# A hybrid decoder trunk on one core: the second slab pair of three kinds of stage turn, four tiles in halves and four at full width

## The chip, the cores and the metric

The kernel runs on one NeuronCore of a Trainium2 chip. The metric is the device time of one execution in microseconds, as the median of several runs; smaller is better.

## The reference, cut to what matters

The trunk has a sequence of 512 tokens and a width of 1024, in float32. Every sub-layer normalises the trunk x over its 1024 features, scales and shifts the result (that is h), multiplies it with large weights and adds a gated result to x:

```python
h = modulate(rmsnorm(x, norm_w), shift, scale)
x = x + FFN_HALF * gate[:, None, :] * swiglu(h, w_gu, w_down)      # four feed-forward sub-layers, 1024 -> 2816 -> 1024
x = x + gm[:, None, :] * mamba2_mixer(h, ...)                       # one state-space mixer
x = x + gm[:, None, :] * swa_sink_attention(h, k_band, v_band, ...) # one windowed attention; h @ w_q makes the queries
```

Between them stands one small projection for the shared keys and values. So the order of stages is feed-forward 0, state-space, feed-forward 1, keys and values, feed-forward 2, queries and attention, feed-forward 3.

## The kernel before, in words

**Layout.** The trunk is kept transposed: 8 tiles of 128 features by 512 tokens. All the large weights come as a stream of slabs of 128 x 1024 (eight 128 x 128 tiles, one for each feature tile k of h). A ring of RING = 4 slots holds them in three forms: `raw` as loaded by SP, `w_hi_sb` (ScalarE's rounded copy, `prep_hi`, L225) and `w_lo_sb` (VectorE's remainder, `prep_lo`, L231). The normalised h is also split, into `h_hi` and `h_lo`. One tile product is three matmuls into the same PSUM bank, `product3` (L237): hi times hi (L239), hi times lo (L240), lo times hi (L241).

**Order and semaphores.** Every engine's program is written out by hand. PE waits for `w_lo` before a slab and counts `slab_used` up when its last tile has been used; ScalarE's `prep_hi` of the slab four places later waits for that count, then VectorE's `prep_lo`, then SP's load.

**Turns between stages.** A new stage needs h of the whole feature width, so all of x has to be final, and the mean square over features has to be known. To keep PE supplied, the 512 tokens are cut into two halves of 256 (`half`, L257). The last output tile of a stage is made half by half (`last_tile_tensor`, L544), and the norm of the first half of the tokens runs while PE works on the second half. `turn_over_scalar` (L494) and `turn_over_vector` (L514) hold the work of the two other engines: `norm_vector` (L390) and `norm_scalar` (L412) for half 0, with ScalarE's and VectorE's preparation of slabs between, then rstd of half 1 and the norm of half 1. VectorE takes two operations per tile and half: the scaled tile (L404) and, after ScalarE's `h_hi` (L417), `h_lo` (L397), each of which counts `h_lo_ready` up.

On PE the first four slabs of the stage, as two pairs, are used half by half by `use_pair_half` (L278). It goes over the eight tiles k; for each it waits, if it is given `ready`, for `h_lo` tile k of this half, and then makes six matmuls of 256 columns (two slabs, three each). The statistics of half 1 (`stat_tensor`, L360) are put at k = 6 of the first pair's half 0. The order is: pair 0 half 0 (with `ready`), pair 1 half 0, pair 0 half 1 (with `ready`), pair 1 half 1. Pair 0 writes banks 0 and 1, pair 1 banks 2 and 3. Below, a "block" is one such call, 48 matmuls in eight tiles of six.

This turn stands in four places: feed-forward 1 and 3 (`ffn_tensor`, L717 to L723, with `first` and `halved`), the state-space stage (`ssm_tensor`, L884 to L899) and the queries (`att_tensor`, L1610 to L1613). Feed-forward 0 begins with `first_quad`, feed-forward 2 and the keys and values have other beginnings. In the state-space stage `steps_half` (24 small products for the time steps, 256 columns each) stands after pair 1 half 0 and again after pair 0 half 1, and `turn_steps` puts four small transposes (L896) ahead of tile k = 2 of pair 1 half 1. They wait for ScalarE (`soft_act`), and VectorE's softplus chain (L1248 to L1265) waits for them. PE's sums of the decays (L907, in the next slab, at its k = 4) wait for that chain. In the query stage `first_scores` puts the scores of attention unit 0 ahead of k = 4 and those of unit 1 ahead of k = 7 of pair 1 half 1 (L1519); unit 1 waits until VectorE has masked unit 0 out of the banks (L1732).

After the turn the stages go on with `use_pair` or `use_slab`, at the full 512 columns.

Of the kernel before, what the change touches and what calls it, by code (L numbers as in the profile page):

```python
# [25 lines left out]
P = 128  # L26
# [67 lines left out]
def trunk(nc, w_stream, w_mod, w_first, w_dt, x_in, c_in, c_32_in, cols_in, ssm_cols_in, ssm_rows_in, att_rows_in, out):  # L94
    ctx = ExitStack()
    with ctx:
        def sem(name):
            return ctx.enter_context(nc.semaphore(name))

        def sb(stack, name, shape, dt=F32):  # L100
            return stack.enter_context(nc.sbuf_tensor(name, shape, dt))
# [13 lines left out]
        h_hi = sb(ctx, "h_hi", [P, DT, T], F32R)  # L115
        h_lo = sb(ctx, "h_lo", [P, DT, T], F32R)
        raw = sb(ctx, "raw", [P, RING, SLAB])
        w_hi_sb = sb(ctx, "w_hi_sb", [P, RING, SLAB], F32R)
        w_lo_sb = sb(ctx, "w_lo_sb", [P, RING, SLAB], F32R)
# [69 lines left out]
        bank = [ctx.enter_context(nc.psum_tensor(f"bank{i}", [P, T], F32)) for i in range(8)]  # L189
# [3 lines left out]
        w_hi, w_lo, slab_used = sem("w_hi"), sem("w_lo"), sem("slab_used")  # L193
# [43 lines left out]
        def product3(ps, s_hi, s_lo, m_hi, m_lo, start, stop):  # L237

            nc.tensor.matmul(ps, s_hi, m_hi, start=start, stop=False)  # L239
            nc.tensor.matmul(ps, s_hi, m_lo, start=False, stop=False)  # L240
            return nc.tensor.matmul(ps, s_lo, m_hi, start=False, stop=stop)  # L241
# [15 lines left out]
        half = (slice(0, T // 2), slice(T // 2, T))  # L257
# [17 lines left out]
        def rs_before(st):  # L275
            return 4 * st - 2 if st else 0

        def use_pair_half(pe, b4, l, banks, m_hi, m_lo, hf, ready=None, stat=None):  # L278
            for k in range(8):
                if k == 6 and stat is not None:  # L280
                    stat_tensor(pe, stat, 1)
                if ready is not None:
                    ready(8 * hf + k)
                w = slice(k * P, (k + 1) * P)
                for q in range(2):
                    s = l + q
                    if k == 0:
                        pe.wait_ge(w_lo, 4 * b4 + s + 1)
                    mm = product3(banks[q][:, half[hf]], w_hi_sb[:, s, w], w_lo_sb[:, s, w],
                                  m_hi[:, k, half[hf]], m_lo[:, k, half[hf]], k == 0, k == 7)  # L290
                    if k == 7 and hf == 1:
                        mm.then_inc(slab_used, 1)

        def use_pair(pe, b4, l, banks, m_hi, m_lo, ready=None):


            for k in range(8):
                if ready is not None:
                    ready(k)
                w = slice(k * P, (k + 1) * P)  # L300
                for q in range(2):
                    s = (l + q) % RING
                    if k == 0:
                        pe.wait_ge(w_lo, 4 * b4 + l + q + 1)
                    mm = product3(banks[q][:, :], w_hi_sb[:, s, w], w_lo_sb[:, s, w], m_hi[:, k, :], m_lo[:, k, :],
                                  k == 0, k == 7)
                    if k == 7:
                        mm.then_inc(slab_used, 1)
# [51 lines left out]
        def stat_tensor(pe, st, hf):  # L360
            pe.wait_ge(ss_step, ss_before(st + 1))
            if hf == 1:
                pe.wait_ge(rs_step, rs_before(st) + 1)
            nc.tensor.matmul(bank[6][:, half[hf]], ones[:, :], sumsq[:, half[hf]], start=True, stop=False)
            pe.wait_ge(sq_ready, ONE + x_before(st) + last_half(st, hf))
            if st == PAIR:
                nc.tensor.matmul(bank[6][:, half[hf]], ones[:, :], c_row[:, half[hf]], start=False, stop=False)
            nc.tensor.matmul(bank[6][:, half[hf]], ones[:, :], tmp[:, 0, half[hf]], start=False,
                             stop=True).then_inc(stat_done, 1)
# [256 lines left out]
        def ffn_turns(eng, mod0, turn, halved):  # L626

            turns = FT // 2
            if mod0 is None:
                if halved:  # L630
                    turn(0, None, 0, True)
                with eng.Fori(int(halved), turns) as i:
                    turn(i, None, 0)
            elif halved:
                turn(0, None, 0, True)
                with eng.Fori(0, MOD_GU) as v:
                    for part in range(2):
                        turn(2 * v + (part + 1), mod0 + v, part)
            else:
                with eng.Fori(0, MOD_GU) as v:  # L640
                    for part in range(2):
                        turn(2 * v + part, mod0 + v, part)
                turn(turns - 1, None, 0)
# [65 lines left out]
        def ffn_tensor(pe, k, n0, hs, st, mod0=None, halved=False):  # L709
            def turn(i, v, part, first=False):  # L710
                b4 = n0 // 4 + i
                ready = lambda j: pe.wait_ge(h_lo_ready, h_before[hs] + j + 1)
                if first and k == 0:
                    first_quad(pe)
                    pe.wait_ge(a_ready, ONE + 1)
                    return
                if first:  # L717
                    for hf in range(2):
                        for u in range(2):
                            use_pair_half(pe, b4, 2 * u, bank[2 * u:2 * u + 2], h_hi, h_lo, hf,  # L720
                                          ready if u == 0 else None, st - 1 if hf == u == 0 else None)
                    pe.wait_ge(a_ready, ONE + FT * k + 1)
                    return  # L723
                for u in range(2):

                    use_pair(pe, b4, 2 * u, bank[2 * u:2 * u + 2], h_hi, h_lo, ready if u == 0 and not halved else None)
            ffn_turns(pe, mod0, turn, halved)
            project_tensor(pe, n0 + GU_SLABS, FT, DOWN_SPJ, a_hi, a_lo,
                           lambda f: pe.wait_ge(a_lo_ready, ONE + FT * k + f + 1), st, 3)
# [143 lines left out]
        def ssm_tensor(pe):  # L873
            n4 = S_IN // 4
# [7 lines left out]
            ready = lambda j: pe.wait_ge(h_lo_ready, h_before[1] + j + 1)  # L882

            use_pair_half(pe, n4, 0, bank[0:2], h_hi, h_lo, 0, ready, 1)  # L884
            use_pair_half(pe, n4, 2, bank[2:4], h_hi, h_lo, 0)
            pe.wait_ge(wdt_split, 2)
            steps_half(0)
            use_pair_half(pe, n4, 0, bank[0:2], h_hi, h_lo, 1, ready)
            steps_half(1).then_inc(dtp_done, 1)

            def turn_steps(f):
                if f == 8 + 2:
                    pe.wait_ge(soft_act, 1)
                    pe.wait_ge(ssm_consts, 6)
                    for c in range(NCH):
                        mm = nc.tensor.transpose(bank[5][:, c * HEADS:(c + 1) * HEADS], rstd[0:HEADS, chunk[c]],  # L896
                                                 ident[0:HEADS, 0:HEADS])
                    mm.then_inc(dtp_done, 1)
            use_pair_half(pe, n4, 2, bank[2:4], h_hi, h_lo, 1, turn_steps)  # L899

# [93 lines left out]
            for k0, k1 in ((0, 6), (6, 8)):  # L996
                for j in range(2):
                    pe.wait_ge(w_lo, S_OUT + 4 + j + 1)
                    for k in range(k0, k1):
                        w = slice(k * P, (k + 1) * P)  # L1000
                        pe.wait_ge(y_lo_ready, ONE + 8 + k + 1)
                        mm = product3(out_bank(j), w_hi_sb[:, (S_OUT + 4 + j) % RING, w], w_lo_sb[:, (S_OUT + 4 + j) % RING, w],
                                      y_hi[:, 8 + k, :], y_lo[:, 8 + k, :], False, k == 7)
# [11 lines left out]
        def out_bank(j):  # L1015
            return bank[(0, 1, 7, 4)[j] if j < 4 else j % 2][:, :]
# [486 lines left out]
        def att_tensor(pe):  # L1503
            n4 = S_Q // 4
            ready = lambda j: pe.wait_ge(h_lo_ready, h_before[5] + j + 1)
# [95 lines left out]

            LATE = (4, 5, 0, 1, 2, 3)

            def first_scores(f):
                if f == 8 + 4:
                    scores(0)
                if f == 8 + 7:
                    scores(1)

            use_pair_half(pe, n4, 0, bank[0:2], h_hi, h_lo, 0, ready, 4)  # L1610
            use_pair_half(pe, n4, 2, bank[2:4], h_hi, h_lo, 0)
            use_pair_half(pe, n4, 0, bank[0:2], h_hi, h_lo, 1, ready)
            use_pair_half(pe, n4, 2, bank[2:4], h_hi, h_lo, 1, first_scores)  # L1613
            query_steps(4, 0, 4)
            scores(2)
            query_steps(4, 4, 8)
# [16 lines left out]
            for hf in range(2):  # L1633
                for j in (DT - 2, DT - 1):
# [6 lines left out]
                    for k in range(8):  # L1641
                        w = slice(k * P, (k + 1) * P)
                        s = (S_O + j) % RING
                        mm = product3(ps, w_hi_sb[:, s, w], w_lo_sb[:, s, w], o_hi[:, k, half[hf]], o_lo[:, k, half[hf]],
                                      k == 0, k == 7)
# [517 lines left out]
```

## Time and profile before

| | us |
|---|---|
| median of 3 runs | 2087.6 |
| lowest, highest | 2087.15, 2088.01 |
| span of the profiled execution, first to last instruction | 2086.5 |
| PE busy in it | 2070.2 |
| VectorE busy | 1162.2 |
| ScalarE busy | 839.9 |

The profile is one execution. The span is what the rows below can be added up against; the median of the runs lies 1.1 us above it. Matmuls are pipelined, so the duration that a row gives for one matmul is its latency and not its price: the price of one is the time from its start to the start of the next.

### The profile page before, as it was taken

How to read it: one execution, taken by the hardware profiler on the slowest of the kernel's cores; microseconds unless marked ns; L12 is line 12 of the kernel's file. 1: busy time of each engine (PE TensorE's matmuls, PEld its weight loads, DVE VectorE, ACT ScalarE, POOL GpSimd, SP SyncE). 2: the span in 40 equal slices, each digit the busy share in tenths (PEclk: the TensorE clock that was granted, in tenths of full speed). 3: DMA queues.
4: the chain of work that ended last, by engine and by line, in shares of the span. 5: the costliest groups of instructions: out<-in, count | busy, mean ns of one | idle time of the engine just before them, and what ended most of it. 6: DMA issues, size and time to landing. Idle time of an engine off the chain costs nothing.

```text
span 2086.5 us, 28043 instructions
## 1 busy us (share of the span) xinstructions
PE 2070.2 (99%) x10606; PEld 1726.6 (83%) x10606; DVE 1162.2 (56%) x1811; ACT 839.9 (40%) x1307; POOL 5.1 (0%) x34
## 2 busy tenths in 40 slices
PE   9999999999999999999999999999999999999998
PEld 6888888987788888888888988888888788888887
DVE  6555566687877754555566653333237964333333
ACT  4233222467667744332222442223226854222222
POOL 0000000000000000000000000000000000000000
PEclk9999999999999999999999999999999999999999
DMA  8555576354444323455567532233332123332322
GB/s 334 184 188 201 201 246 231 129 139 132 117 134 133 108 80 112 153 190 201 198 225 259 168 100 87 95 101 106 96 111 61 52 65 97 101 101 93 109 91 71
DMA packets 83075, 291.90 MB, mean 140 GB/s; under 512 B 8880, under 2 KB 11824, under 8 KB 82352
## 3 DMA queue, kind: packets, MB, share of 16 engines
q1 hardware_dynamic: 82704, 290.62, 42.1%
q8 instruction: 57, 0.93, 0.2%
q14 instruction: 26, 0.21, 0.0%
q10 hardware_dynamic: 288, 0.13, 0.0%
HBM read 288.49 MB, written 2.23 MB: 139 GB/s over the span
## 4 chain that ended last, share of the span: by engine, by line
PE 92%; DVE 3%; ACT 2%; issue 1%; DMA 1%; SPq 0%; ACTq 0%; DVEq 0%
PE bank L239 29%; PE bank L240 29%; PE bank L241 29%; DVE tmp L404 1%; DMA raw<-w_stream 1%; PE bank L861 1%; PE bank L1519 1%; DVE w_lo_sb L234 1%; PE bank L1554 1%; PE bank L1534 1%; PE bank L870 1%; DVE h_lo L397 1%; ACT w_hi_sb L229 1%; PE bank L865 0%; DMA sums<-sums_rows 0%
## 5 line engine op out<-in xcount | busy, mean ns | idle before, releaser
L239 PE MATMUL bank<-h_hi,w_hi_sb 128*128 128x512 f32 (+1 forms) x1984 | 754.5, 380 | 3.2 <-DVE h_lo L468 1.2
L241 PE MATMUL bank<-h_hi,w_lo_sb 128*128 128x512 f32 (+1 forms) x1984 | 745.2, 376 | 0.0
L240 PE MATMUL bank<-h_lo,w_hi_sb 128*128 128x512 f32 (+1 forms) x1984 | 745.0, 376 | 0.0
L234 DVE TENSOR_TENSOR w_lo_sb<-raw,w_hi_sb 128x1024 fp32r<-128x1024 f32 x356 | 421.7, 1198 | 105.8 <-ACT w_hi_sb L229 101.7
L239 PEld LDWEIGHTS bank<-h_hi,w_hi_sb 128*128 128x128 f32 x1984 | 373.5, 188 | 76.9 <-issue 5.9
L241 PEld LDWEIGHTS bank<-h_hi,w_lo_sb 128*128 128x128 f32 x1984 | 373.3, 188 | 68.3
L240 PEld LDWEIGHTS bank<-h_lo,w_hi_sb 128*128 128x128 f32 x1984 | 373.6, 188 | 65.6 <-issue 0.2
L229 ACT ACTIVATE w_hi_sb<-raw 128x1024 fp32r<-128x1024 f32 x356 | 354.0, 1028 | 69.3 <-PE bank L241 66.0
L783 DVE TENSOR_TENSOR tmp<-tmp,bank 128x512 f32<-128x512 f32 x88 | 60.5, 688 | 413.5 <-ACT tmp L743 209.1
L239 PE MATMUL bank<-a_hi,w_hi_sb 128*128 128x512 f32 (+1 forms) x792 | 290.1, 366 | 0.0
L241 PE MATMUL bank<-a_hi,w_lo_sb 128*128 128x512 f32 (+1 forms) x792 | 289.4, 365 | 0.0
L240 PE MATMUL bank<-a_lo,w_hi_sb 128*128 128x512 f32 (+1 forms) x792 | 289.4, 365 | 0.0
L743 ACT ACTIVATE tmp<-bank 128x512 f32<-128x512 f32 x88 | 52.6, 598 | 551.2 <-PE bank L241 551.2
L321 DVE SCALAR_TENSOR_TENSOR mod_raw<-mod_raw,c_row 128x1024 f32<-128x1024 f32 x144 | 175.7, 1220 | 28.9 <-DMA mod_raw<-w_mod 27.8
L239 PEld LDWEIGHTS bank<-a_hi,w_hi_sb 128*128 128x128 f32 x792 | 149.4, 189 | 24.3
L240 PEld LDWEIGHTS bank<-a_lo,w_hi_sb 128*128 128x128 f32 x792 | 149.4, 189 | 24.2
L241 PEld LDWEIGHTS bank<-a_hi,w_lo_sb 128*128 128x128 f32 x792 | 149.4, 189 | 24.0
L338 ACT ACTIVATE tmp<-x_trunk 128x512 f32<-128x512 f32 x35 | 22.2, 633 | 298.3 <-DVE x_trunk L616 261.1
L786 DVE TENSOR_TENSOR a_lo<-tmp,a_hi 128x512 f32 (+1 forms) x88 | 61.0, 693 | 81.7 <-ACT a_hi L745 81.7
L616 DVE SCALAR_TENSOR_TENSOR x_trunk<-bank,gate_col,x_trunk 128x512 f32<-128x512 f32 x28 | 21.0, 750 | 129.8 <-PE bank L241 129.8
L745 ACT ACTIVATE a_hi<-tmp 128x512 f32 (+1 forms) x88 | 55.6, 632 | 90.8 <-DVE tmp L783 90.8
L404 DVE SCALAR_TENSOR_TENSOR tmp<-x_trunk,scale_col,rstd 128x256 f32<-128x256 f32 (+1 forms) x88 | 44.2, 512 | 26.4 <-issue 16.2
(229 smaller groups left out, 1651.7 us busy)
## 6 DMA issues: line engine op xcount, KB each, us to landing
raw<-w_stream SPq DMA_DIRECT2D x356, 512.0 KB, 4.1
mod_raw<-w_mod SPq DMA_DIRECT2D x144, 512.0 KB, 4.7
sums<-sums_rows SPq DMA_DIRECT2D x7, 1024.0 KB, 8.8
decays<-decay_rows SPq DMA_DIRECT2D x8, 768.0 KB, 4.1
first_mod<-w_mod SPq DMA_DIRECT2D x10, 512.0 KB, 15.4
first_mod<-w_first SPq DMA_DIRECT2D x3, 1024.0 KB, 19.0
x_trunk<-x_in SPq DMA_DIRECT2D x2, 1024.0 KB, 6.1
trunk_out<-x_trunk SPq DMA_DIRECT2D x2, 512.0 KB, 2.8
```

Source lines behind the costliest of these rows:

```text
L229: nc.scalar.activation(w_hi_sb[:, s, 0:width], raw[:, s, 0:width], ACT.Copy).then_inc(w_hi, 1)
L234: nc.vector.tensor_tensor(w_lo_sb[:, s, 0:width], raw[:, s, 0:width], w_hi_sb[:, s, 0:width], ALU.subtract).then_inc(w_lo, 1)
L239: nc.tensor.matmul(ps, s_hi, m_hi, start=start, stop=False)
L240: nc.tensor.matmul(ps, s_hi, m_lo, start=False, stop=False)
L241: return nc.tensor.matmul(ps, s_lo, m_hi, start=False, stop=stop)
L321: nc.vector.scalar_tensor_tensor(w, w, 1.0, c_row[:, :], ALU.mult, ALU.mult, accum_out=to).then_inc(mod_step, 1)
L338: nc.scalar.activation(tmp[:, 0, :], x[:, j, :], ACT.Square).then_inc(sq_ready, 1)
L404: nc.vector.scalar_tensor_tensor(norm_tile(j, hf), x[:, j, at], scale_col[:, j:j + 1], rstd[:, at], ALU.mult, ALU.mult).then_inc(t_ready, 1)
L743: nc.scalar.activation(tmp[:, 0, :], bank[2 * u][:, :], ACT.Silu).then_inc(silu_done, 1)
L745: nc.scalar.activation(a_hi[:, f, :], tmp[:, 1, :], ACT.Copy).then_inc(a_hi_ready, 1)
L783: nc.vector.tensor_tensor(tmp[:, 1, :], tmp[:, 0, :], bank[2 * u + 1][:, :], ALU.mult).then_inc(a_ready, 1)
L786: nc.vector.tensor_tensor(a_lo[:, f, :], tmp[:, 1, :], a_hi[:, f, :], ALU.subtract).then_inc(a_lo_ready, 1)
```

## The change

`use_pair_half` gets a number of tiles, `k1`. Pair 1 uses only tiles 0 to 3 in halves, and a new function, `use_pair_rest`, then makes tiles 4 to 7 at the full 512 columns, for both slabs, behind the four half tiles of half 1. The first matmul of half 1 is no longer marked as the start of an accumulation where `k1` is 4, since both halves of the bank are then still open. `slab_used` of pair 1 is counted up in the new function, and the small steps of the state-space stage and the scores of the query stage move to other tiles (k = 5, and k = 5 and 7, of the full-width ones). VectorE's, ScalarE's, SP's and POOL's programs aren't touched.

```diff
-        def use_pair_half(pe, b4, l, banks, m_hi, m_lo, hf, ready=None, stat=None):
-            for k in range(8):
+        def use_pair_half(pe, b4, l, banks, m_hi, m_lo, hf, ready=None, stat=None, k1=8):
+
+            for k in range(k1):
...
-                                  m_hi[:, k, half[hf]], m_lo[:, k, half[hf]], k == 0, k == 7)
+                                  m_hi[:, k, half[hf]], m_lo[:, k, half[hf]], k == 0 and (hf == 0 or k1 == 8), k == 7)
...
+        SPLIT = 4
+
+        def use_pair_rest(pe, l, banks, m_hi, m_lo, between=None):
+            for k in range(SPLIT, 8):
+                if between is not None:
+                    between(k)
+                w = slice(k * P, (k + 1) * P)
+                for q in range(2):
+                    mm = product3(banks[q][:, :], w_hi_sb[:, l + q, w], w_lo_sb[:, l + q, w], m_hi[:, k, :], m_lo[:, k, :],
+                                  False, k == 7)
+                    if k == 7:
                         mm.then_inc(slab_used, 1)
...
                     for hf in range(2):
-                        for u in range(2):
-                            use_pair_half(pe, b4, 2 * u, bank[2 * u:2 * u + 2], h_hi, h_lo, hf,
-                                          ready if u == 0 else None, st - 1 if hf == u == 0 else None)
+                        use_pair_half(pe, b4, 0, bank[0:2], h_hi, h_lo, hf, ready, None if hf else st - 1)
+                        use_pair_half(pe, b4, 2, bank[2:4], h_hi, h_lo, hf, k1=SPLIT)
+                    use_pair_rest(pe, 2, bank[2:4], h_hi, h_lo)
...
-            use_pair_half(pe, n4, 2, bank[2:4], h_hi, h_lo, 0)
+            use_pair_half(pe, n4, 2, bank[2:4], h_hi, h_lo, 0, k1=SPLIT)
             pe.wait_ge(wdt_split, 2)
             steps_half(0)
             use_pair_half(pe, n4, 0, bank[0:2], h_hi, h_lo, 1, ready)
             steps_half(1).then_inc(dtp_done, 1)
 
-            def turn_steps(f):
-                if f == 8 + 2:
+            def turn_steps(k):
+                if k == 5:
...
-            use_pair_half(pe, n4, 2, bank[2:4], h_hi, h_lo, 1, turn_steps)
+            use_pair_half(pe, n4, 2, bank[2:4], h_hi, h_lo, 1, k1=SPLIT)
+            use_pair_rest(pe, 2, bank[2:4], h_hi, h_lo, turn_steps)
...
-            def first_scores(f):
-                if f == 8 + 4:
+            def first_scores(k):
+                if k == 5:
                     scores(0)
-                if f == 8 + 7:
+                if k == 7:
                     scores(1)
 
             use_pair_half(pe, n4, 0, bank[0:2], h_hi, h_lo, 0, ready, 4)
-            use_pair_half(pe, n4, 2, bank[2:4], h_hi, h_lo, 0)
+            use_pair_half(pe, n4, 2, bank[2:4], h_hi, h_lo, 0, k1=SPLIT)
             use_pair_half(pe, n4, 0, bank[0:2], h_hi, h_lo, 1, ready)
-            use_pair_half(pe, n4, 2, bank[2:4], h_hi, h_lo, 1, first_scores)
+            use_pair_half(pe, n4, 2, bank[2:4], h_hi, h_lo, 1, k1=SPLIT)
+            use_pair_rest(pe, 2, bank[2:4], h_hi, h_lo, first_scores)
```

## Rows read from the trace of the kernel before

**Rows 1.** The page: PE's busy time, and its granted clock in 40 slices.

```profile
PE 2070.2 (99%) x10606; PEld 1726.6 (83%) x10606; DVE 1162.2 (56%) x1811; ACT 839.9 (40%) x1307; POOL 5.1 (0%) x34
...
PEclk9999999999999999999999999999999999999999
```

**Rows 2.** Waits of PE, longest first: waiter, releaser, us in total, times, longest.

```profile
PE bank L239 <- DVE w_lo_sb L234: 1.2, 3, 0.5
...
PE bank L239 <- DVE h_lo L397: 0.6, 3, 0.2
```

**Rows 3.** Timeline, PE, feed-forward 1: start us, us, engine, line, operation, count.

```profile
831.61 0.28 PE L239 MATMUL bank<-h_hi,w_hi_sb 128*128 128x256 f32 x1
...
840.25 0.28 PE L239 MATMUL bank<-h_hi,w_hi_sb 128*128 128x256 f32 x1
...
846.01 0.40 PE L239 MATMUL bank<-h_hi,w_hi_sb 128*128 128x512 f32 x1
...
867.80 0.39 PE L239 MATMUL bank<-h_hi,w_hi_sb 128*128 128x512 f32 x1
```

**Rows 4.** Timeline, PE, in the turns of state-space, queries and feed-forward 3.

```profile
401.43 0.28 PE L239 MATMUL bank<-h_hi,w_hi_sb 128*128 128x256 f32 x1
...
407.05 0.28 PE L239 MATMUL bank<-h_hi,w_hi_sb 128*128 128x256 f32 x1
...
1581.37 0.28 PE L239 MATMUL bank<-h_hi,w_hi_sb 128*128 128x256 f32 x1
...
1723.07 0.28 PE L239 MATMUL bank<-h_hi,w_hi_sb 128*128 128x256 f32 x1
```

**Rows 5.** Timeline, DVE: `h_lo` of half 1 in the four turns.

```profile
401.53 0.48 DVE L397 SCALAR_TENSOR_TENSOR h_lo<-tmp,mod,h_hi 128x256 fp32r<-128x256 f32 x1 [0.18 <-ACT h_hi L417]
...
832.12 0.48 DVE L397 SCALAR_TENSOR_TENSOR h_lo<-tmp,mod,h_hi 128x256 fp32r<-128x256 f32 x1 [0.18 <-ACT h_hi L417]
...
837.54 0.48 DVE L397 SCALAR_TENSOR_TENSOR h_lo<-tmp,mod,h_hi 128x256 fp32r<-128x256 f32 x1 [0.18 <-ACT h_hi L417]
...
1581.97 0.47 DVE L397 SCALAR_TENSOR_TENSOR h_lo<-tmp,mod,h_hi 128x256 fp32r<-128x256 f32 x1
...
1587.38 0.48 DVE L397 SCALAR_TENSOR_TENSOR h_lo<-tmp,mod,h_hi 128x256 fp32r<-128x256 f32 x1 [0.18 <-ACT h_hi L417]
...
1723.56 0.48 DVE L397 SCALAR_TENSOR_TENSOR h_lo<-tmp,mod,h_hi 128x256 fp32r<-128x256 f32 x1 [0.18 <-ACT h_hi L417]
...
1728.98 0.48 DVE L397 SCALAR_TENSOR_TENSOR h_lo<-tmp,mod,h_hi 128x256 fp32r<-128x256 f32 x1 [0.18 <-ACT h_hi L417]
```

**Rows 6.** Timeline, PE and DVE, feed-forward 3, pair 0 half 0, tiles 2 to 4.

```profile
1713.40 0.39 PE L239 MATMUL bank<-h_hi,w_hi_sb 128*128 128x256 f32 x1 [0.16 <-DVE h_lo L397]
...
1714.22 0.36 PE L239 MATMUL bank<-h_hi,w_hi_sb 128*128 128x256 f32 x1
...
1715.38 0.39 PE L239 MATMUL bank<-h_hi,w_hi_sb 128*128 128x256 f32 x1 [0.21 <-DVE h_lo L397]
...
1713.66 0.48 DVE L397 SCALAR_TENSOR_TENSOR h_lo<-tmp,mod,h_hi 128x256 fp32r<-128x256 f32 x1
...
1714.85 0.48 DVE L397 SCALAR_TENSOR_TENSOR h_lo<-tmp,mod,h_hi 128x256 fp32r<-128x256 f32 x1
```

**Rows 7.** Timeline, PE and DVE, state-space: transposes, end of the softplus chain, sums of decays.

```profile
417.07 0.43 PE L896 MATMUL bank<-ident,rstd 32*128 32x32 f32 x4
...
423.97 0.29 DVE L1265 SCALAR_TENSOR_TENSOR a_tok<-dt_tok,ssm_rows 128x128 f32<-128x128 f32 x1
...
424.60 0.27 PE L907 MATMUL bank<-a_tok,after 128*128 128x128 f32 x1
```

**Rows 8.** Timeline, PE and DVE, query stage: scores of units 0 and 1, masks of unit 0.

```profile
1592.98 0.93 PE L1519 MATMUL bank<-k_all,q_all 64*128 64x128 f32 x8
...
1596.18 1.13 PE L1519 MATMUL bank<-k_all,q_all 64*128 64x256 f32 x8
...
1594.01 1.02 DVE L1732 TENSOR_TENSOR probs<-bank,mask 128x384 f32<-128x384 f32 x2 [0.63 <-PE bank L1519]
```

More of the change, by code:

```diff
@@ L289, in use_pair_half @@
                     mm = product3(banks[q][:, half[hf]], w_hi_sb[:, s, w], w_lo_sb[:, s, w],
-                                  m_hi[:, k, half[hf]], m_lo[:, k, half[hf]], k == 0, k == 7)
+                                  m_hi[:, k, half[hf]], m_lo[:, k, half[hf]], k == 0 and (hf == 0 or k1 == 8), k == 7)
                     if k == 7 and hf == 1:
+                        mm.then_inc(slab_used, 1)
+        SPLIT = 4
[8 more added lines that the diff above has]
+                    if k == 7:
                         mm.then_inc(slab_used, 1)
```

## The prediction

> **What bounds the kernel now.** I read the page first. PE is busy for 2070.2 of 2086.5 us, and its granted clock is at the upper of its two levels (2.4 GHz) in all 40 slices [rows 1], so only PE's own time and PE's waits count. The list of PE's waits comes next: the waits for `w_lo` in the whole execution come to 1.2 us, those for `h_lo` in the turns to 0.6 us [rows 2]. PE therefore hardly waits, and a change in the turns can win only by fewer or cheaper matmuls, and loses whatever new wait it makes. Last I read the timeline of the four turns, where the start of one matmul to the start of the next is what it costs PE. Two questions are open: what a matmul of 256 columns costs against one of 512, and how early h of the second half is ready against the moment when PE asks for it.
>
> **Term 1: halves made whole.** In each of the four turns pair 1 loses 48 matmuls of 256 columns (tiles 4 to 7, two slabs, three matmuls, two halves) and gets 24 of 512. From 831.61 to 840.25 us there are 72 of 256 columns (pair 1's last four tiles of half 0 and pair 0's whole half 1): 8.64 / 72 = 0.1200 us each. From 846.01 to 867.80 there are 96 of 512 columns: 21.79 / 96 = 0.2270 us [rows 3]. Two halves for one whole saves 0.2400 - 0.2270 = 0.0130 us; 24 per turn is 0.31 us, and over four turns **-1.25 us**. The 24 fewer weight loads of a turn lie beside the matmuls and are part of these spacings.
>
> The Trainium skill (TensorE: Matmul & The Clock Gate, section "Back-to-back issue gap") gives the gap of a warm matmul as its columns divided by 2.4 GHz plus 2.5 ns. By that, as an estimate, a pair of halves costs 218.3 ns and a whole one 215.8, so that four turns would save 0.24 us only; the trace disagrees, and the measured spacings decide.
>
> **Term 2: the cover that goes.** PE needs `h_lo` of half 1 when it begins pair 0 half 1. Before, pair 1 half 0 stands ahead of that with 48 matmuls, 5.76 us; after, with 24, so PE gets there 2.88 us earlier. That is the moment at which it begins tile 4 of pair 1 half 0 today. Nothing that makes h moves: the statistics of half 1 stay in pair 0 half 0, and the programs of ScalarE and VectorE are the same. So I compare that moment with the end of the first `h_lo` of half 1 (a row's start plus its duration):
>
> - feed-forward 1: PE at 831.61 [rows 3], `h_lo` at 832.12 + 0.48 = 832.60 [rows 5]: late by 0.99 us.
> - queries: 1581.37 [rows 4], 1581.97 + 0.47 = 1582.44 [rows 5]: late by 1.07.
> - feed-forward 3: 1723.07 [rows 4], 1723.56 + 0.48 = 1724.04 [rows 5]: late by 0.97.
> - state-space: here `steps_half(0)` stands between. From tile 4 at 401.43 to pair 0 half 1 at 407.05 are 5.62 us, of which 24 halves are 2.88, so the steps take 2.74 [rows 4]. PE would come at 404.17, and `h_lo` is there at 401.53 + 0.48 = 402.01 [rows 5]: 2.16 us of slack, no wait.
>
> Then PE runs behind VectorE. The eighth `h_lo` ends at 838.02, 5.42 us after the first, and the same 5.42 stands in the other two turns [rows 5], while PE asks for the eighth tile only 7 x 0.72 = 5.04 us after the first. So the last tile sets the end. How PE behaves when it is paced like this is seen in half 0 today: `h_lo` tile 4 ends at 1714.85 + 0.48 = 1715.33, PE begins at 1715.38, 0.05 later; a tile that follows a wait takes 1714.22 - 1713.40 = 0.82 us in place of 0.72 [rows 6]. Tile 3 shows the slack it then has: `h_lo` at 1714.14, PE at 1714.22. From there the eighth tile would start some 0.20 after its `h_lo` and take 0.72. I choose this middle course. PE ends pair 0 half 1 at (first `h_lo` + 5.42 + 0.20 + 0.72) where it would have ended, unstalled, at (its arrival + 5.76). The difference is the lateness plus 0.58: 1.57, 1.65 and 1.55 us, together **+4.77 us**.
>
> Bounds from both sides: at the least the eighth tile starts 0.05 after its `h_lo` and takes 0.72, lateness plus 0.43, together 4.32. At the most all eight tiles take 0.82 after a start 0.07 late, 6.63 in place of 5.76, lateness plus 0.87, together 5.64. Nothing below zero is possible here, since the matmuls of pair 0 stay the same.
>
> **What moves at no cost, and what covers it.** (a) State-space: the four transposes move from tile 2 of pair 1 half 1 to tile 5 of the full-width ones. PE passes `steps_half(1)` 2.88 us earlier, then makes 24 halves and 6 wholes (4.24 us) where it made 12 halves (1.44), so they come at 417.07 - 2.88 + 2.80 = 416.99. ScalarE's copy has been started 2.88 us earlier and doesn't hold them. VectorE's chain behind them ends 423.97 + 0.29 - 417.07 = 7.19 us after them; PE's sums of decays came 424.60 - 417.07 = 7.53 us after them. Between the two stand now 18 wholes (4.09) where 36 halves stood (4.32), so they come 7.30 after them [rows 7]. That leaves 0.11 us; without it a wait of some tenths, no more. (b) Queries: the scores move to tiles 5 and 7. Unit 1 needs the masks of unit 0, which end at 1594.01 + 1.02 = 1595.03, 2.05 us after PE begins unit 0's scores; PE came back after 3.20 us and comes now after 0.9 + 2.7, about 3.7 [rows 8]. No wait. (c) Pair 1's slabs are released at the turn's end as before; pair 0's are released some 1.3 us earlier, and the next pair in these slots is asked for after 24 halves and 24 wholes (8.3 us) in place of 5.8. ScalarE and VectorE get more time, but PE doesn't wait there now, so that this brings nothing. SP's and POOL's queues have no step moved; SP's loads follow the same counts. (d) The other start mark on a matmul has no duration.
>
> **Sum.** -1.25 + 4.77 = +3.52 us; PE is the bound behind each turn and has no idle time there to give it back. The sum is a difference, so I add it to the median of the runs, 2087.6 (the profiled execution's span of 2086.5 would become 2090.0): **2091.1 us**, or +0.17%. About 0.2%, 4.2 us, is what a measurement of this kernel can tell from no change; by that bound my forecast is "within 0.2%", on the slow side. With the ends of term 2 it is 3.07 to 4.39 us.
>
> **Rivals.**
> - *The chase is dearer* (slower by over 0.2%). Place: pair 0 half 1 in the three turns. If PE doesn't get back to 0.72 per tile while it follows VectorE, each tile costs 0.82: +5.64 - 1.25 = +4.39, 2092.0 us. It decides from 1.81 us of stall per turn (5.42 in all). For it: 0.82 behind a wait in half 0; against: tile 3, whose `h_lo` was there 0.08 before it, shows no wait [rows 6]. A late softplus chain in (a) would add to it. Chance 0.16.
> - *A whole tile saves almost nothing.* If a whole matmul costs here what two halves do, +4.77, 2092.4 us. This is the direction of the skill's formula above, which gives +4.53. The spacings in this very kernel speak against it. Chance 0.04.
> - *No stall.* If PE doesn't wait at pair 0 half 1, because h comes earlier than today or because a later wait gives the time back, only term 1 is left: 2086.3 us, within 0.2%. For it: the change would make sense only so; against: the three rows of `h_lo`, and waits behind the turns that come to well under 1 us. Chance 0.13.
> - *Faster by over 0.2%.* The earlier release of pair 0's slabs would have to end waits for `w_lo`. Their sum and that for `h_lo` is 1.8 us [rows 2]; with term 1 that is 3.1 us, 2084.5, and still short of 4.2. Chance 0.04.
> - My forecast has the rest, 0.63.
>
> **Numbers.** Time 2091.1. The range leaves out the last two rivals (0.17). Its upper end is 2092.4 with the scatter of the runs, 2092.8. Its lower end is the case that one of the three turns doesn't stall, +1.9, 2089.5. Faster 0.04, within 0.2% 0.63 + 0.13 = 0.76, slower 0.16 + 0.04 = 0.20.
>
> **What the changed profile would show.** PE's list of waits has three new ones on `h_lo` L397 of about 1 us each, in feed-forward 1, queries and feed-forward 3, and none in state-space. The timeline has PE's first tile of pair 0 half 1 about 0.05 us behind the first `h_lo` of half 1, and the block ends 6.3 us after it. 24 matmuls of 512 columns in each turn are 0.227 us apart. Each of the three turns is 1.2 to 1.3 us longer, the state-space turn 0.3 us shorter. I am wrong if `h_lo` of half 1 ends earlier against pair 0 half 0 than today, if the block ends later than 6.5 us after the first `h_lo`, or if a later stage is shorter by a us or more.

## Result, and the profile after

The changed kernel takes 2091.61 us as the median of 20 runs (2090.51 to 2092.09), beside 2087.99 us for the kernel before, measured on the same chip (20 runs, 2086.93 to 2088.40). The ratio is 1.0017, with a 95% interval of 1.0011 to 1.0023: slower by 3.6 us, and within the 0.2% that the prediction named as its bound. The profiled execution has a span of 2089.9 us, 3.4 us more than before. That answers to rows 1 as follows (busy time and granted clock, from the page of the changed kernel):

```profile
PE 2072.2 (99%) x10510; PEld 1723.5 (82%) x10510; DVE 1161.9 (56%) x1811; ACT 840.5 (40%) x1307; POOL 5.1 (0%) x34
...
PEclk9999999999999999999999999999999999999999
```

PE has 96 matmuls fewer, as it should, and yet 2.0 us more of busy time, so busy time is no price here. About 1.0 of it comes from the turns: part of the stalls read below is no idle time but slower tiles, and these count as busy. The other 1.2 lies at the start of the program, which the change doesn't touch. There PE's granted clock stands at 0.50 from 19 to 22 us in this execution and at 1.00 in the profile before; PE is busy for longer and then has no wait for `h_lo` of feed-forward 0, which was 1.2 us before. It costs nothing: the state-space turn begins at 391.37 us, before at 391.40. In a slice of 52 us such a dip doesn't show in the PEclk row. The instruction counts of the other engines are the same.

Two lines of PE's list of waits answer to rows 2 (the rest of the list, 5.0 us here, lies at the two ends of the program and at the keys and values, and the only change in it is the wait at the start just named):

```profile
PE bank L239 <- DVE h_lo L411: 3.3, 6, 1.0
...
PE bank L239 <- DVE w_lo_sb L234: 1.2, 3, 0.5
```

The `h_lo` line is L397 before and L411 here. Its waits have grown from 3 to 6 and from 0.6 to 3.3 us, and the waits for slabs are what they were. The three new ones are the three turns' first tile of pair 0 half 1. The timeline, PE first and then VectorE's `h_lo` in the same three turns, answers to rows 3 to 5:

```profile
831.04 0.28 PE L241 MATMUL bank<-h_hi,w_lo_sb 128*128 128x256 f32 x1
832.20 0.38 PE L239 MATMUL bank<-h_hi,w_hi_sb 128*128 128x256 f32 x1 [0.89 <-DVE h_lo L411]
...
833.02 0.36 PE L239 MATMUL bank<-h_hi,w_hi_sb 128*128 128x256 f32 x1
...
833.81 0.37 PE L239 MATMUL bank<-h_hi,w_hi_sb 128*128 128x256 f32 x1
...
838.49 0.28 PE L239 MATMUL bank<-h_hi,w_hi_sb 128*128 128x256 f32 x1
...
841.37 0.40 PE L239 MATMUL bank<-h_hi,w_hi_sb 128*128 128x512 f32 x1
...
846.84 0.39 PE L239 MATMUL bank<-h_hi,w_hi_sb 128*128 128x512 f32 x1
...
1583.30 0.39 PE L239 MATMUL bank<-h_hi,w_hi_sb 128*128 128x256 f32 x1 [0.98 <-DVE h_lo L411]
...
1726.31 0.39 PE L239 MATMUL bank<-h_hi,w_hi_sb 128*128 128x256 f32 x1 [0.88 <-DVE h_lo L411]
...
831.66 0.48 DVE L411 SCALAR_TENSOR_TENSOR h_lo<-tmp,mod,h_hi 128x256 fp32r<-128x256 f32 x1 [0.18 <-ACT h_hi L431]
...
837.08 0.48 DVE L411 SCALAR_TENSOR_TENSOR h_lo<-tmp,mod,h_hi 128x256 fp32r<-128x256 f32 x1 [0.18 <-ACT h_hi L431]
...
1582.77 0.47 DVE L411 SCALAR_TENSOR_TENSOR h_lo<-tmp,mod,h_hi 128x256 fp32r<-128x256 f32 x1
...
1725.77 0.48 DVE L411 SCALAR_TENSOR_TENSOR h_lo<-tmp,mod,h_hi 128x256 fp32r<-128x256 f32 x1 [0.18 <-ACT h_hi L431]
```

Read it in feed-forward 1. The last matmul of pair 1's first half starts at 831.04, so PE could begin pair 0 half 1 at 831.16. The first `h_lo` ends at 831.66 + 0.48 = 832.14, and PE begins at 832.20. It then follows VectorE at 0.79 to 0.82 us a tile (832.20, 833.02, 833.81) and ends the block at 838.49. Without a wait the block would have ended at 831.16 + 5.76 = 836.92, so the stall is 1.57 us. Then come 24 halves, and 24 wholes in 846.84 - 841.37 = 5.47 us.

The same reading of all four turns, where "length" runs from the first matmul of the turn to the first one after it (us):

| turn | length before | length after | PE could begin pair 0 half 1 | began | block took | stall |
|---|---|---|---|---|---|---|
| state-space | 30.45 | 30.23 | 404.13 | 404.13 | as before | 0 |
| feed-forward 1 | 25.43 | 26.71 | 831.16 | 832.20 | 6.29 | 1.57 |
| queries | 26.70 | 28.15 | 1582.16 | 1583.30 | 6.28 | 1.66 |
| feed-forward 3 | 25.83 | 27.09 | 1725.27 | 1726.31 | 6.28 | 1.56 |

The turns are together 3.8 us longer and the span 3.4; the rest of the program differs by 0.4 us only. The query turn is 1.45 us longer, more than the 1.2 to 1.3 that the prediction named; the two others lie in it.

### The profile page after: what moved, and what is told of

It reads as the page before. It is cut to its first block, busy times and chain, and to the rows that moved or that the text cites. A ratio compares the mean times of both kernels' runs of the same rounds, so it can differ in the third digit from the quotient of the medians.

```text
span 2089.9 us, 27851 instructions
## 1 busy us (share of the span) xinstructions
PE 2072.2 (99%) x10510; PEld 1723.5 (82%) x10510; DVE 1161.9 (56%) x1811; ACT 840.5 (40%) x1307; POOL 5.1 (0%) x34
## 4 chain that ended last, share of the span: by engine, by line
PE 94%; DVE 3%; ACT 2%; issue 1%; ACTq 0%; DVEq 0%; POOL 0%; POOLq 0%
PE bank L239 30%; PE bank L240 29%; PE bank L241 29%; DVE tmp L418 1%; PE bank L875 1%; PE bank L1534 1%; PE bank L884 1%; PE bank L665 1%; PE bank L1569 1%; PE bank L1549 1%; DVE h_lo L411 1%; ACT w_hi_sb L229 1%; PE bank L879 1%; ACT L391 0%; PE bank L866 0%
## 5 line engine op out<-in xcount | busy, mean ns | idle before, releaser
L239 PEld LDWEIGHTS bank<-h_hi,w_hi_sb 128*128 128x128 f32 x1952 | 367.0, 188 | 80.4 <-issue 5.9
L241 PEld LDWEIGHTS bank<-h_hi,w_lo_sb 128*128 128x128 f32 x1952 | 367.0, 188 | 69.5
L240 PEld LDWEIGHTS bank<-h_lo,w_hi_sb 128*128 128x128 f32 x1952 | 367.3, 188 | 67.0 <-issue 0.2
```

## Experiments

The theory: the loss is cover that was taken away, in three turns, and the whole tiles by themselves gain. The main rival: the full-width rest costs by itself, for instance because both slabs are released at its end, or because both halves of a bank stay open. Where a ratio stands below, it is against the kernel before on the same chip; its interval is about 0.1% (2 us) each way. A span is that of one execution, and the executions of one kernel scatter by up to three us, so the finer differences rest on the lengths of the turns: where nothing was changed in a turn they agree within 0.02 us from trace to trace. All turn lengths are read as in the table above.

**1. Work put into the gap (filler).** The strongest test: more work, and no more time.

```diff
+        def filler(pe):
+            for n in range(12):
+                nc.tensor.matmul(bank[7][:, half[0]], w_hi_sb[:, 2, 0:P], h_hi[:, 0, half[0]], start=True, stop=True)
...
                     for hf in range(2):
+                        if hf == 1:
+                            filler(pe)
                         use_pair_half(pe, b4, 0, bank[0:2], h_hi, h_lo, hf, ready, None if hf else st - 1)
...
             use_pair_half(pe, n4, 2, bank[2:4], h_hi, h_lo, 0, k1=SPLIT)
+            filler(pe)
             use_pair_half(pe, n4, 0, bank[0:2], h_hi, h_lo, 1, ready)
```

> The changed kernel with 12 further matmuls of 256 columns ahead of pair 0 half 1 in the three turns that stall; their product isn't used, and nothing that is used is left out. 4.3 us of work for PE. Theory (lost cover): they fill the stall, which falls from 1.57 to about 0 a turn, so the time stays within -0.5 to +0.3 us of the changed kernel. Rival (no stall, or another cause): the time rises by the whole 4.3 us over the changed kernel, +7.8 over the kernel before.

Measured: 2091.81 us, ratio 1.0018 (1.0008 to 1.0027), span 2090.1 us, 0.2 more than the changed kernel. Feed-forward 1, queries and feed-forward 3 take 26.70, 28.16 and 27.11 us, where the changed kernel takes 26.71, 28.15 and 27.09. The timeline of feed-forward 1, PE, at the end of the filler and the start of pair 0 half 1:

```profile
832.36 0.52 PE L299 MATMUL bank<-h_hi,w_hi_sb 128*128 128x256 f32 x3
832.72 0.28 PE L239 MATMUL bank<-h_hi,w_hi_sb 128*128 128x256 f32 x1
```

The filler (L299) runs straight into the block, with no wait between. 4.3 us of matmuls cost 0.2 us, less than the scatter of the runs, and nothing in the turns: the stall is idle time of PE, and the rival is out for these turns. It isn't filled perfectly, since the block still takes 5.88 to 5.99 us in place of 5.76; near its end PE catches up with VectorE.

**2. The turn with other cover, alone (ssm_only).**

```diff
-                        use_pair_half(pe, b4, 2, bank[2:4], h_hi, h_lo, hf, k1=SPLIT)
-                    use_pair_rest(pe, 2, bank[2:4], h_hi, h_lo)
+                        use_pair_half(pe, b4, 2, bank[2:4], h_hi, h_lo, hf)
...
-            use_pair_half(pe, n4, 2, bank[2:4], h_hi, h_lo, 1, k1=SPLIT)
-            use_pair_rest(pe, 2, bank[2:4], h_hi, h_lo, first_scores)
+            use_pair_half(pe, n4, 2, bank[2:4], h_hi, h_lo, 1, first_scores)
```

> Only the state-space turn has the split at four tiles; the other three are as before. Theory: 24 wholes for 48 halves save 0.31 us, and steps_half(0) covers the wait, so -0.3 us against the kernel before, too little to be told apart in the times but visible in the length of the turn. Rival (the rest itself costs): a quarter of +3.5, +0.9 us, in this turn.

Measured: 2087.78 us, ratio 0.9999 (0.9989 to 1.0008), span 2085.9. The state-space turn takes 30.23 us, 0.22 less than before; the three others 25.44, 26.71 and 25.83, within 0.01 us of before. So the split gains where the cover holds. The gain is 0.22 and not 0.31.

**3. Less and more of the split (split6, split3, split2).** The number of tiles in halves is changed, with the same edit in each:

```diff
-        def use_pair_rest(pe, l, banks, m_hi, m_lo, between=None):
-            for k in range(SPLIT, 8):
+        def use_pair_rest(pe, l, banks, m_hi, m_lo, between=None, k0=4):
+            for k in range(k0, 8):
...
-                        use_pair_half(pe, b4, 2, bank[2:4], h_hi, h_lo, hf, k1=SPLIT)
-                    use_pair_rest(pe, 2, bank[2:4], h_hi, h_lo)
+                        use_pair_half(pe, b4, 2, bank[2:4], h_hi, h_lo, hf, k1=6)
+                    use_pair_rest(pe, 2, bank[2:4], h_hi, h_lo, k0=6)
```

and likewise in the query turn (6, 3 or 2) and the state-space turn (6, 4 and 4). With six, the transposes and the scores of unit 0 move ahead of half tile 5 of half 1.

> Pair 1 keeps six tiles in halves in all four turns, two at full width. Theory (lost cover): PE comes to pair 0 half 1 only 1.44 us earlier than in the kernel before, so the first h_lo of half 1 (late by 0.97 to 1.07 us at four tiles) is there 0.4 us ahead and the last one about in time; stall 0 to 0.1 us a turn. 12 whole matmuls a turn in place of 24 halves save 0.16 us each turn. Time against the kernel before -0.6 to -0.3 us, no wait for h_lo L411 in pair 0 half 1. Rival (the full-width rest itself costs, by its late release of slabs or its accumulation over both halves): half as many whole tiles, half of the loss, +1.8 us. Second rival (the loss lies elsewhere in the program): no relation, about +3.5 us.

Measured: 2088.83 us, ratio 1.0005 (0.9995 to 1.0014), span 2086.6, 0.1 more than before. The three turns take 25.44, 26.84 and 25.82 us (before 25.43, 26.70, 25.83): no wait at the first tile, but the block takes 5.88 to 6.00 us, since its last tiles come at VectorE's pace, and that gives back the 0.16 that the wholes save. The big wait is gone as the theory has it. The interval alone would still allow the rival's +1.8 us; the turns don't, as they are as long as before. Against my -0.6 to -0.3, 0.5 us were lost behind the state-space turn: from its start to the start of feed-forward 1 are 429.6 us, before 429.2, though the turn itself is 0.1 shorter. I had put the transposes at half tile 5, which leaves VectorE's softplus chain of 7.2 us less time than it needs before PE wants its result. The trace has that wait, PE at the sums of the decays:

```profile
424.70 0.49 PE L921 MATMUL bank<-a_tok,after 128*128 128x128 f32 x2 [0.44 <-DVE a_tok L1279]
```

Neither the kernel before nor the changed one has it. It accounts for 0.44 of the 0.5 us; the transposes weren't put back by themselves.

> Three tiles in halves in the feed-forward and query turns, four in the state-space turn. Lateness 1.69 to 1.79 us, stall lateness plus 0.58, 6.9 us in all, less 1.5 for 114 whole matmuls: +5.4 us against the kernel before, if the granted clock stays at its upper level. With two tiles PE waited 2.3 us at a time and the clock fell in two of the three turns; if a wait of 1.7 us is enough for that, the turns are longer by a further us or more each.

Measured: 2094.29 us, ratio 1.0028 (1.0018 to 1.0039), +5.7 us, span 2092.3, +5.8 us, forecast +5.4. The turns take 27.35, 28.80 and 27.74 us, and PE waits up to 1.7 us at a time without the clock falling.

> Pair 1 has two tiles in halves and six at full width in the two feed-forward turns and the query turn; the state-space turn stays at four. Theory (lost cover): PE comes 1.44 us earlier still, lateness 2.41 to 2.51 us, stall lateness plus 0.58, 3.0 us in each of the three turns, 9.1 in all; 132 whole matmuls save 1.72 us; +7.4 us against the kernel before. Rival (the rest itself costs): in proportion to the whole tiles, 132 / 96 of +3.5, +4.8 us.

Measured: 2097.22 us, ratio 1.0045 (1.0031 to 1.0059), +9.2 us; the span is 2097.6, +11.1, where +7.4 was forecast and the rival had +4.8. The profiled execution is one of two at 2099.3 and 2099.4 us; the three others took 2096.4 to 2097.2, so what follows of the clock is read from one of the two longer executions, and how the others went no trace shows. Two waits of the timeline, PE, one in feed-forward 1 and one in the query stage:

```profile
832.72 0.58 PE L239 MATMUL bank<-h_hi,w_hi_sb 128*128 128x256 f32 x1 [2.32 <-DVE h_lo L409]
...
1587.25 0.39 PE L239 MATMUL bank<-h_hi,w_hi_sb 128*128 128x256 f32 x1 [2.41 <-DVE h_lo L409]
```

The first matmul behind the wait takes 0.58 us in feed-forward 1 and 0.39 in the query stage. The stretches of feed-forward 1 and of feed-forward 3 say why. Each line has the stretch, its length, the busy time and number of instructions of PE, of its weight loads, of VectorE, ScalarE and POOL, then PE's granted clock:

```profile
832.00:834.00 2.00, 1.28 (x6) 1.28 (x7) 1.82 (x6) 1.17 (x4) 0.00 (x0) 0.50 0.22 90
834.00:836.00 2.00, 2.00 (x11) 2.00 (x11) 2.00 (x6) 1.41 (x3) 0.00 (x0) 0.50 0.00 0
836.00:838.00 2.00, 2.00 (x11) 2.00 (x10) 1.82 (x5) 1.43 (x3) 0.00 (x0) 0.50 0.00 0
838.00:840.00 2.00, 2.00 (x16) 2.00 (x16) 0.08 (x1) 0.87 (x1) 0.00 (x0) 0.84 0.00 0
...
1733.00:1735.00 2.00, 2.00 (x11) 2.00 (x11) 2.00 (x7) 1.25 (x3) 0.00 (x0) 0.50 0.00 0
1735.00:1737.00 2.00, 2.00 (x14) 2.00 (x13) 1.75 (x5) 1.59 (x3) 0.00 (x0) 0.66 0.00 0
```

The granted clock stands at 0.50 (1.2 GHz) for almost seven microseconds in feed-forward 1, from 0.9 us before PE resumes, and for a good three in feed-forward 3, from 1.4 us after PE has resumed (its first matmul still takes 0.39 us). PE then makes 11 matmuls in 2 us where it makes 16 to 17, and pair 0 half 1 takes 8.44 and 7.40 us in place of 6.29. In the query stage PE waited just as long, the clock stayed at 1.00, and the block took 6.29. The two turns cost 2.15 + 1.11 = 3.3 us more; 7.4 + 3.3 = 10.7, beside 10.9 in the four turns and 11.1 in the span.

**4. As many whole tiles as the cover allows (fit).** The edit is that of experiment 3, with two tiles in halves in the state-space turn and six in the three others.

> As many whole tiles as the cover allows: six tiles in halves in the feed-forward and query turns, two in the state-space turn, where steps_half(0) covers. Theory: 36 whole matmuls save 0.47 us in the state-space turn, 12 save 0.16 in each other turn and are given back by restarts (0.16 in each, seen in split6); -0.5 us against the kernel before, and the state-space turn 0.2 us shorter than in the changed kernel. Rival (each whole tile costs): 72 of 96 whole matmuls, +2.6 us.

Measured: 2088.10 us, ratio 0.9998 (0.9989 to 1.0007), span 2086.2, 0.3 less than before. The state-space turn takes 30.06 us, 0.39 less than before and 0.17 less than in the changed kernel; the others 25.44, 26.83 and 25.82. The proportional rival's +2.6 us is outside the interval. But the best that this edit can do without an earlier h is lost in the measurement.

**5. The cover kept and the wait gone: h earlier (tab_before, tab_after).** What makes h of half 1 late? ScalarE's timeline of the changed kernel in feed-forward 3, from its last slab copies to the first `h_hi` of half 1:

```profile
1719.17 1.99 ACT L229 ACTIVATE w_hi_sb<-raw 128x1024 fp32r<-128x1024 f32 x2
1721.18 1.28 ACT L590 ACT_TABLE_LOAD   x1
1722.48 0.47 ACT L389 ACTIVATE rstd<-bank,eps 128x256 f32<-128x256 f32 x1
1722.97 1.28 ACT L391 ACT_TABLE_LOAD   x1
1724.26 0.42 ACT L391 ACTIVATE rstd<-rstd 128x256 f32<-128x256 f32 x1
1725.23 0.91 ACT L431 ACTIVATE h_hi<-tmp,mod 128x256 fp32r<-128x256 f32 x2 [0.55 <-DVE tmp L418]
```

Two table loads of 1.28 us, one ahead of Ln and one ahead of Exp, stand in this chain. The Trainium skill (ScalarE: Activation LUTs, section "Table sets: the hidden batching unit") says that a set with both functions exists, so that one load serves both. This case's traces agree: with that set, none of the 13 loads of 1.28 us that the changed kernel has at the Exp of its norms is left. The edit takes it, in the kernel before and in the changed one; Ln and Exp then come from another set of tables.

```diff
-            nc.scalar.preload_act_table_set("natural_log")
+            nc.scalar.preload_act_table_set("natural_log_exp_and_others")
...
                     prep_hi(act, n1 // 4, 3)
-                    log_tables()
...
-            log_tables()
             square_half(act, 6, 1)
```

> The kernel before with one table set for Ln and Exp (natural_log_exp_and_others) in place of two, and without the reload ahead of rstd of half 1 in the turns and at the end; two table loads of 1.28 us go from ScalarE's chain ahead of half 1 in each turn. It is the base for tab_after. Where the turns are covered anyway, h of half 1 coming 2.05 us earlier brings nothing; what it can gain is the small waits of pair 0 half 0 (about 1 us over all turns), one load of 1.28 us at the end of the program and up to 1.28 at its start: -3.6 to -2.3 us against the kernel before.

> The changed kernel with the same table set. rstd of half 1 is ready sooner, and VectorE begins its norm when its slab work ends, some 2.05 us earlier; PE then comes to pair 0 half 1 after the first h_lo (1.0 us of slack, 0.6 at the last tile). Theory (lost cover): no stall, and against tab_before only the cheaper whole tiles are left, -1.25 us; against the kernel before -4.8 to -3.5. Rival (the full-width rest costs, whatever the cover): +3.5 us against tab_before, about 0 against the kernel before.

Measured: tab_before 2082.60 us, ratio 0.9973 (0.9963 to 0.9983), span 2080.8; tab_after 2081.29 us, ratio 0.9966 (0.9954 to 0.9978), span 2079.6. ScalarE's timeline of tab_after at the same place, then PE's first tile of pair 0 half 1 and VectorE's first `h_lo` of that half:

```profile
1711.64 1.99 ACT L229 ACTIVATE w_hi_sb<-raw 128x1024 fp32r<-128x1024 f32 x2
1713.54 0.45 ACT L389 ACTIVATE rstd<-bank,eps 128x256 f32<-128x256 f32 x1
1714.03 0.42 ACT L391 ACTIVATE rstd<-rstd 128x256 f32<-128x256 f32 x1
1715.51 0.91 ACT L431 ACTIVATE h_hi<-tmp,mod 128x256 fp32r<-128x256 f32 x2 [1.07 <-DVE tmp L418]
...
1717.63 0.28 PE L241 MATMUL bank<-h_hi,w_lo_sb 128*128 128x256 f32 x1
1717.75 0.28 PE L239 MATMUL bank<-h_hi,w_hi_sb 128*128 128x256 f32 x1
...
1716.05 0.49 DVE L411 SCALAR_TENSOR_TENSOR h_lo<-tmp,mod,h_hi 128x256 fp32r<-128x256 f32 x1 [0.18 <-ACT h_hi L431]
```

The loads are gone, the first `h_lo` ends at 1716.54, and PE comes at 1717.75 without a pause; the block takes 5.76 us in all three turns. Now the same change to the matmuls that costs 3.6 us on top of the kernel before gains on top of tab_before: every turn is shorter, by 0.23, 0.30, 0.21 and 0.31 us (state-space, feed-forward 1, queries, feed-forward 3), 1.05 together, the span by 1.2 and the median by 1.3. The rival's +3.5 doesn't occur. The intervals of the two ratios overlap, but all six runs of tab_after (at most 2081.95 us) lie under all nine of tab_before (at least 2082.15), which were measured together, and the turns show where.

Tab_after is the fastest kernel of this study: 7.3 us under the kernel before, and, by the two ratios, 0.9966 and 1.0017, about 0.5% under the changed one. Tab_before did more than the -3.6 to -2.3 forecast: -6.0. I had counted pair 0 half 0, the start and the end. The end is 1.3 us shorter, but the state-space turn begins only 0.1 us sooner, though a wait of 2.8 us at the start falls to 1.5. In the trace, feed-forward 1's turn alone is 1.28 us shorter (24.15), because the wait for slab 3, which ScalarE also prepares sooner, went as well. PE's waits in tab_before have 0.2 us left for `w_lo`:

```profile
PE bank L239 <- DVE w_lo_sb L234: 0.2, 1, 0.2
```

Between the end of that turn and the start of the query turn lie another 1.6 us, a stretch that holds the keys and values, whose turn waited for `w_lo` too and which I had left out.

## Why the prediction was right

The forecast was 2091.1 us (+3.5); 2091.61 was measured, +3.6 against a base that was 0.4 us higher in that measurement. That the two differences agree to 0.1 us is in part luck: the turns cost 3.8 us, 0.25 more than forecast, the rest of the profiled execution was 0.4 shorter, and the runs of a kernel scatter by more than either. The mechanism is what held. Step by step:

- **What bounds** (PE alone, hardly any waits): right. Whatever the splits and the filler put into the turns or took out of them went through to the span, up to 0.4 us. The prediction read the clock from slices of 52 us, which hide a dip of a few microseconds, and passed over PE's other waits, 6.2 us in all; neither bears on the turns.
- **Term 2, the lost cover**: 4.77 forecast, 1.57 + 1.66 + 1.56 = 4.79 measured. The three parts, lateness, the pace of VectorE and the end 0.2 + 0.72 us behind the last `h_lo`, held one by one; the middle course between the bounds was right: the eighth tile of feed-forward 1 starts 0.2 us behind its `h_lo`, at 837.77, and takes 0.72.
- **Term 1, the whole tiles**: the right sign and mechanism, but over-sized. The prediction had 1.25 us; the turns without a stall (tab_after against tab_before) give 1.05, 0.30 to 0.31 in the feed-forward turns and 0.21 to 0.23 in the two turns where transposes or scores stand among the wholes. What takes the 0.1 there wasn't tried.
- **State-space covered by `steps_half(0)`**: right, 404.13 with no wait.
- **What moves at no cost**: right for the places that the change chose. The transposes come at 416.98 us, 416.99 was forecast, and VectorE's chain ends 0.15 us ahead of the sums that want it, 0.11 was forecast. Split6 shows how thin (a) is: with the transposes at another tile PE waits 0.44 us for that chain.
- **The rivals**: "the chase is dearer" (5.64) and "a whole tile saves nothing" are refuted by the two terms above; "no stall" is refuted by the three waits, and comes true only once h is made earlier. "Faster by the earlier release of slabs": waits for `w_lo` were 1.2 us before and 1.2 after.

What the working left out is a limit that it didn't reach: it kept the granted clock at its upper level for any length of wait. That holds for the waits of the turns in this change and in split3, and fails in split2.

## What to carry to other kernels

Work that is cut in pieces to bridge a dependency is not waste until its cover has been counted: compare the moment at which the bound engine will arrive with the end of the row that it needs, and add the pace of the producer, because here, where VectorE made a tile in 0.77 us and PE used one in 0.72, the last piece and not the first set the end. If the piece is wanted whole, shorten the chain behind it first (here two table loads of 1.28 us); the same edit then turned from +3.6 to -1.3 us. And an idle gap is cheap to fill: 4.3 us of matmuls in these gaps cost 0.2.

## What the runs showed of the hardware that I had not expected

- In the profiled execution of split2 a wait of PE of 2.3 to 2.4 us amid dense matmuls was followed by the lower clock level (0.50 of full, 1.2 GHz) in two turns out of three, for a good three and almost seven microseconds, at a price of 1.1 and 2.15 us; the waits of up to 1.7 us in split3 and of 1.0 in the changed kernel were not.
- The length of the wait alone doesn't decide it. At the start of the program, where eight of the ten kernels have the same wait of 2.8 us, the clock fell to 0.50 for a good three microseconds in four traces (the changed kernel, filler, ssm_only, split6) and stayed at 1.00 in the four others (before, split3, split2, fit). Where it fell, the wait for `h_lo` of feed-forward 0 behind it was gone; in the four others it is 1.0 to 1.4 us.
- PE behind a just-finished producer takes 0.79 to 0.82 us for six matmuls of 256 columns that take 0.72 otherwise, so that in split6, filler and fit 0.12 to 0.24 us are lost in a block without one wait long enough for the list of waits.
